# Prompt attention of a decoder step: causal masks added by VectorE in PSUM instead of by mask products on TensorE

## The diff under test

The four mask products of a pair of heads are left out, and the score products close the accumulation and signal the row maximum. VectorE adds a 128 x 128 float32 table of 0 and -1e30 to the last 128 key columns of both heads in PSUM and waits for that before the row maximum. The table is loaded directly as float32, without the wait for the second layer's norm and without the cast to bfloat16 that the table before had.

```diff
--- before.py
+++ after.py
@@ -101,13 +101,7 @@
     cmp_ = np.where((n_r[:, None] == p[None, :] // 16) & (p[None, :] % 16 < 15), 0.0, NEG)
     grp = (g_r[:, None] == np.arange(4)[None, :]).astype(np.float32)
     smp = np.concatenate([new, cmp_, grp], 1).astype(np.float32)
-    causal = np.zeros((2, 64, 2 * P + P), np.float32)
-    r, q, c = np.arange(64)[:, None], p[None, :], np.arange(64)[None, :]
-    causal[:, :, 0:P] = q == r
-    causal[:, :, P:2 * P] = np.where(q < 64, r == 63, (r < 63) & (q - 64 == r))
-    causal[:, :, 2 * P:2 * P + 64] = np.where(c > r, NEG, 0.0)
-    causal[:, :, 2 * P + 64:] = np.where((c > r) | (r == 63), NEG, 0.0)
-    causal = causal.reshape(P, 3 * P)
+    causal = np.where(p[None, :] > p[:, None], np.float32(NEG), np.float32(0.0)).astype(np.float32)
     return {"c_base": base, "c_tril": tril, "c_att": att, "c_smp": smp, "c_causal": causal}
 
 
@@ -258,8 +252,8 @@
 
 
         TC = [at(f"TC{gp}", [P, QT, 8, NC], F32, s_at + gp * 4096) for gp in range(2)]
-        (CA, CBF, GT, CVT, CKT, CVK), e = packed(
-            tmp_at, ("CA", [P, N_CA], F32), ("CBF", [P, 3 * P], BF16), ("GT", [P, QT, 48], F32),
+        (CA, CAUSAL, GT, CVT, CKT, CVK), e = packed(
+            tmp_at, ("CA", [P, N_CA], F32), ("CAUSAL", [P, P], F32), ("GT", [P, QT, 48], F32),
             ("CVT", [P, NCOL], F32), ("CKT", [P, NCOL], F32), ("CVK", [2 * NC, 2, P], F32))
         assert e <= tmp_end, (e, tmp_end)
         (KN, GS, SGT, ST8, QS, QU, OS), e = packed(
@@ -267,7 +261,7 @@
             ("ST8", [P, 96], F32), ("QS", [P, KD, NS], F32), ("QU", [P, KD, NS], F32), ("OS", [P, KD, NS], F32))
         assert e <= 229344, e
         VN = [KVO[0:NS, 512 * b + 768:512 * b + 1024] for b in range(2)]
-        CVS = at("CVS", [P, 2, P], F32, tmp_at + size([P, N_CA], F32) + 768 + size([P, QT, 48], F32))
+        CVS = at("CVS", [P, 2, P], F32, tmp_at + size([P, N_CA], F32) + size([P, P], F32) + size([P, QT, 48], F32))
         PTAB = at("PTAB", [1, 16], I32, s_end - 64)
         COS, SIN = CA[:, C_COS:C_COS + T], CA[:, C_SIN:C_SIN + T]
 
@@ -1173,8 +1167,7 @@
             sp.wait_ge(g_ready.sem, 8 + KF)
             sp.wait_ge(tile_done.sem, U0["in1"])
             sp.dma_start(CA[:, :], a["c_att"]).then_inc(d_ca, 16)
-            sp.wait_ge(rstd_ok.sem, 3)
-            sp.dma_start(SQ[:, 0, 0:3 * P], a["c_causal"]).then_inc(d_ca, 16)
+            sp.dma_start(CAUSAL[:, :], a["c_causal"]).then_inc(d_ca, 16)
             sp.dma_start(PTAB[:, :], a["page_table"].rearrange("n g -> (n g)").rearrange("(o x) -> o x", o=1)
                          ).then_inc(d_pt, 16)
             for e in range(2):
@@ -1465,16 +1458,8 @@
                     pe.wait_ge(exp_done.sem, 4 * (hu - 1) + 2 * jj + 2)
                 for e in range(2):
                     r = slice(e * HD, (e + 1) * HD)
-                    pe.matmul(PG[:, jj, e, 0:n], P0[r, QR[gp * 4 + 2 * jp + jj], i * P:(i + 1) * P],
-                              P0[r, KV_TILE[br] + gp, 0:n],
-                              start=True, stop=False)
-                for x in range(2):
-                    for e in range(2):
-                        r = slice(e * HD, (e + 1) * HD)
-                        mm = pe.matmul(PG[:, jj, e, n - P + x * 64:n - HD + x * 64], CBF[r, x * P:(x + 1) * P],
-                                       CBF[r, 2 * P + x * 64:2 * P + (x + 1) * 64], start=False, stop=x == 1)
-                        if x:
-                            s_done.on(mm)
+                    s_done.on(pe.matmul(PG[:, jj, e, 0:n], P0[r, QR[gp * 4 + 2 * jp + jj], i * P:(i + 1) * P],
+                                        P0[r, KV_TILE[br] + gp, 0:n], start=True, stop=True))
 
             todo = list(range(4 * len(PAIRS)))
 
@@ -1695,9 +1680,6 @@
                 if n == 11:
                     dve.wait_ge(tile_out.sem, U0["inq"] + 2)
                     prompt_ct(dve, 0)
-                if n == 13:
-                    vec.on(dve.tensor_copy(CBF[:, :], SQ[:, 0, 0:3 * P]))
-                    dve.wait_ge(vec.sem, vec.now)
                 if n == 9:
                     dve.wait_ge(rope_ok.sem, 4)
                     for br in range(2):
@@ -1794,6 +1776,8 @@
 
                 n, o = (STEPS[hu][1] + 1) * P, 4 * (hu % 2) + 2 * jj
                 dve.wait_ge(s_done.sem, 4 * hu + 2 * jj + 2)
+                own = PG[:, jj, :, n - P:n]
+                chain(dve.tensor_tensor(own, own, CAUSAL[:, :].unsqueeze(1).to_broadcast([P, 2, P]), ALU.add))
                 nb_ok.on(dve.tensor_reduce(NB[:, o:o + 2], PG[:, jj, :, 0:n], AX.X, ALU.max, negate=True))
 
             def norm(hu, jj):
```

## The computation

```python
def block(i):                      # 128 queries
    qpos = i * QBLOCK + jnp.arange(QBLOCK)
    ...
def nsa_core(q, q_rot, qpos, ck, cv, fetch, wk, wv, wpos, gates, key_len):
    ...
    s = jnp.einsum('bqghd,bgqkd->bghqk', q_rot, k_sel) * SCALE
    smask = (kpos <= qpos[None, None, :, None])[:, :, None]
    p_slc = jax.nn.softmax(jnp.where(smask, s, NEG_INF), axis=-1)
    o_slc = jnp.einsum('bghqk,bgqkd->bqghd', p_slc, v_sel)
    s = jnp.einsum('bqghd,bwgd->bghqw', q_rot, wk) * SCALE
    wmask = (wpos[None, :] >= 0) & (dist >= 0) & (dist < WINDOW)
    p_win = jax.nn.softmax(jnp.where(wmask, s, NEG_INF), axis=-1)
    o_win = jnp.einsum('bghqw,bwgd->bqghd', p_win, wv)
    return gates[..., 0:1] * o_cmp + gates[..., 1:2] * o_slc + gates[..., 2:3] * o_win
```

## The kernel as it stood

| | |
|---|---|
| median of three runs | 1318.75 us (1316.86 to 1318.97) |
| span of the profiled execution | 1315.0 us |
| TensorE busy | 1268.5 us, 96% |
| TensorE weight loads | 1188.0 us, 90% |
| VectorE busy | 722.0 us, 55% |
| ScalarE busy | 648.4 us, 49% |
| GpSimd busy | 812.9 us, 62% |
| share of the chain that ended last: TensorE, VectorE, GpSimd | 24%, 1%, 1% |

### One profiled run, no edit

One profiled execution on the slowest core, in us unless ns is written; L12 is line 12 of the kernel. 1 busy time (PEld: TensorE's weight loads), 2 busy tenths in 40 slices (PEclk: granted clock), 3 DMA queues, 4 the chain that ended last, 5 costly groups with the idle time before them and its releaser, 6 DMA issues. The chain is left out here.

```text
span 1315.0 us, 27442 instructions
## 1 busy us (share of the span) xinstructions
PE 1268.5 (96%) x10530; PEld 1188.0 (90%) x10530; DVE 722.0 (55%) x1215; ACT 648.4 (49%) x1160; POOL 812.9 (62%) x703
## 2 busy tenths in 40 slices
PE   6999999999999999999999998989999999999997
PEld 6999999999999999999987555657999999999997
DVE  5448587777776222221746777654877777761112
ACT  5412367776775333311223566643677767753332
POOL 7435358888888666644411554541588888886662
PEclk8999999999999999999999999999999999999999
DMA  5222223343333333335875042031233433423331
GB/s 185 97 90 72 98 65 98 102 123 98 97 110 86 88 88 88 118 97 147 204 153 105 18 139 70 1 89 33 65 97 106 120 98 97 114 82 90 98 98 65
DMA packets 211067, 127.87 MB, mean 97 GB/s; under 512 B 31868, under 2 KB 206004, under 8 KB 210958
## 3 DMA queue, kind: packets, MB, share of 16 engines
q1 hardware_dynamic: 210958, 126.40, 34.6%
HBM read 117.82 MB, written 5.38 MB: 94 GB/s over the span
## 5 line engine op out<-in xcount | busy, mean ns | idle before, releaser
L2205 POOL TENSOR_TENSOR WL<-WR,WH 128x512 fp32r<-128x512 f32 x236 | 318.6, 1382 | 272.5 <-ACT WH L537 272.5
L477 PE MATMUL PG<-G,WH 128*128 128x260 f32 x1856 | 298.7, 283 | 3.2 <-POOL WL L2205 3.2
L477 PEld LDWEIGHTS PG<-G,WH 128*128 128x128 f32 x1856 | 253.2, 188 | 5.8 <-POOL WL L2205 5.4
L537 ACT ACTIVATE WH<-WR 128x2048 fp32r<-128x2048 f32 x59 | 112.9, 1914 | 285.4 <-PE PG L477 249.7
L477 PE MATMUL PG<-H,WH 128*128 128x260 f32 x1312 | 216.8, 287 | 5.9 <-POOL WL L2205 3.8
L862 PE MATMUL M<-HB,WH 128*128 128x260 f32 x1056 | 196.4, 284 | 3.4 <-DVE TA L912 2.1
L477 PEld LDWEIGHTS PG<-H,WH 128*128 128x128 f32 x1312 | 181.1, 190 | 7.4 <-POOL WL L2205 3.9
L477 PE MATMUL PG<-G,WL 128*128 128x260 f32 x928 | 186.8, 282 | 0.0
L714 POOL TENSOR_TENSOR WL<-WR,WH 128x512 fp32r<-128x512 f32 x132 | 170.2, 1302 | 20.6 <-ACT WH L706 20.6
L862 PEld LDWEIGHTS M<-HB,WH 128*128 128x128 f32 x1056 | 162.4, 188 | 5.4 <-POOL WL L714 3.2
L1345 POOL TENSOR_SCALAR PB<-PB,ST,GT 128x512 f32<-128x512 f32 (+3 forms) x128 | 80.5, 639 | 124.8 <-DVE ST L1803 124.4
(11 more groups left out here) (291 smaller groups left out, 2405.4 us busy)
## 6 DMA issues: line engine op xcount, KB each, us to landing
WR<-in_w_ffn_in SPq DMA_DIRECT2D x88, 512.0 KB, 4.7
WR<-in_w_in SPq DMA_DIRECT2D x32, 512.0 KB, 4.6
WR<-in_w_ffn_out SPq DMA_DIRECT2D x32, 384.0 KB, 4.0
WR<-in_w_ffn_out SPq DMA_DIRECT2D x32, 320.0 KB, 3.3
WR<-in_w_in SPq DMA_DIRECT2D x18, 256.0 KB, 4.0
WR<-in_w_out SPq DMA_DIRECT2D x8, 512.0 KB, 3.9
PST<-in_cache_kv SPq DMA_DIRECT2D x32, 128.0 KB, 2.3
WR<-in_w_out SPq DMA_DIRECT2D x16, 256.0 KB, 5.1
```

The source lines that it names most:

```text
L477: mm = pe.matmul(PG[:, par, hf, 0:HALF], w, x, start=(first and at_k == 0 and n == 0), stop=(last and at_k == nk - 1 and n == 2))
L537: w_hi.on(act.activation(WH[:, b, :], WR[:, b, :], ACT.Copy))
L2205: low = pool.tensor_tensor(WL[:, b, c:c + 512], WR[:, b, c:c + 512], WH[:, b, c:c + 512].bitcast(F32), ALU.subtract)
```

## A guess before measuring

TensorE was taken as the engine with least slack in the prompt's attention, with VectorE becoming level. About 5 us won where TensorE leads, less 3 us lost where VectorE leads, gave 2 us net: 1316.5 us, range 1309 to 1324.

## Measured

The kernel now needs 0.60% more time.

| | before | changed | ratio, 95% interval |
|---|---|---|---|
| first measurement, medians | 1318.86 us | 1324.69 us (1323.87 to 1328.49) | 1.0060 [1.0045, 1.0075] |
| repeated with the experiments | 1316.37 us | 1322.40 us (1320.10 to 1326.15) | 1.0042 [1.0026, 1.0057] |
| span of the first profiled execution | 1315.0 us | 1326.7 us | |
| TensorE busy | 1268.5 us | 1275.9 us | |
| VectorE busy | 722.0 us | 744.6 us | |

What follows compares the result with a forecast made beforehand.

Steps and rivals of the forecast that it cites:

- After 780 us TensorE sets the pace: Prompt's attention after 780 us: TensorE still leads and keeps about half of its share, about 5 us won where it leads.
- The removal frees 10 to 15 us of TensorE's order: Prompt's attention: dropping 64 groups of four mask products, at 0.15 to 0.23 us each, saves TensorE 10 to 15 us.
- An addition costs VectorE 0.45 us with its wait: Prompt's attention: 64 added VectorE additions over 2 x 128 columns, 0.45 us each with the wait, 29 us in all.
- Between 740 and 780 us VectorE leads: Prompt's attention, 740 to 780 us: some 15 additions raise VectorE from 30 to 37 us against TensorE's 33; 3 us lost.
- VectorE waits 32 us for masks: Prompt's attention: VectorE's 32 us of waiting for masks can hold the additions only where they fall in the right place.
- TensorE and VectorE become level: Prompt's attention, about 170 us: VectorE's load becomes 145 us and TensorE's 144 to 149 us.
- No difference outside the stage: Rest of the kernel, outside the prompt's attention: no difference expected.
- The other side: Prompt's attention: VectorE's order limits the whole stage, part of 64 x 0.2 = 13 us exposed, about 1326 us; slower: chance 0.27.

## Review

### Why the prediction was wrong

The prediction was 1316.5 us, range 1309 to 1324, with a faster kernel as the likeliest case. Measured were 1324.69 us against 1318.86 us for the kernel before (+0.60% [0.45, 0.75]), and 1322.40 against 1316.37 us when repeated (+0.42% [0.26, 0.57]). "The stage" is here the time from the first to the last transposes of the probabilities, 155.5 us in the kernel before and 167.2 us in the first profile of the changed one.

**Main cause: the additions stand in VectorE's order ahead of the row maxima and of the copies that TensorE waits for.** With the same work put into the kernel before and nothing removed, the stage grew from 155.5 to 161.2 us at full clock; the four executions were 0.74% [0.52, 0.96] slower, of which falls of the clock in the executions without a profile may be a part. The removal pays back only a third: without the additions and without the mask products the stage took 153.6 us, 1.9 us less, and the time fell by 0.17% [0.05, 0.30]. At full clock the change thus costs 3.9 us: with TensorE's waits filled, the changed kernel's stage was 159.4 us. The changed kernel's executions whose mean clock was 1.000 took 1320.1 us, and those of the kernel before 1315.5 to 1316.2 us.

**Second cause: the granted clock falls in the stage, behind waits of TensorE.** The two profiled executions had two falls and one fall to 1.2 GHz in the stage, 17 and 6.8 us together, and stages of 167.2 and 161.9 us; with TensorE kept busy in two of the waits there was no fall, and 159.4 us. That is 7.8 and 2.5 us on top, so in the first profile the clock is the larger part of the 11.7 us. By the times of all executions it is about half at most: the kernel with the waits filled took 1.0029 times the kernel before [1.0019, 1.0038], the changed kernel 1.0060 [1.0045, 1.0075] and, when repeated, 1.0042 [1.0026, 1.0057], which overlaps. How often the clock falls differs between executions. That the change makes falls more frequent rests on one trace of the kernel before and two of the changed one, and is not shown beyond them.

Point by point:

- *After 780 us TensorE sets the pace, keeps about half of what the removal frees, and about 5 us are won.* This is the step that failed. At full clock (TensorE's waits filled) the changed kernel lost another 1.5 us from the transposes that start at 781 us in the kernel before to the end of the stage. The removal alone won 1.4 us there, and the additions' work alone lost 2.7 us: VectorE's order held TensorE up there too.
- *The removal frees 10 to 15 us of TensorE's order.* This is the mis-sized term under it. The sum was built from 0.15 us from the first mask record to the next operation, and from the record's length, 0.23 us. But the next operation cannot follow the score product at once either: without the masks it comes 0.42 us after the score product's start, with them 0.48 us (128 columns), and 1.06 against 1.11 us (512 columns). A group costs 0.05 to 0.06 us, 64 of them 3 to 4 us. With the removal alone TensorE was busy 3.3 us less in the stage and idle 1.3 us more, and 1.9 us of the gain reached the stage's length.
- *An addition costs VectorE 0.45 us with its wait, 29 us in all.* Right: 0.426 us, and 0.46 us from an addition's start to the maximum behind it (719.29 to 719.75 us).
- *Between 740 and 780 us VectorE leads, and 3 us are lost.* Near: the changed kernel with its waits filled lost 2.1 us between the transposes that start at 740.4 and at 781.4 us in the kernel before. The mechanism, VectorE's order ahead of the maxima and copies, was right; that it ends there was not.
- *VectorE waits 32 us for masks, which can hold the additions where they fall in the right place.* The waits ended with the mask products, but they were mostly waits for the scores: without masks VectorE still waits 21.6 us, ahead of its additions, so its slack and its delays lie in different places.
- *TensorE and VectorE become level, at 145 of 170 us.* Compared were sums of busy time, and TensorE's was taken too low by the mis-sized removal. What set the end were the waits in order: with the additions' work in the kernel before, TensorE's five largest waits grew from 7.6 to 11.6 us, at scores that wait for exponentials and at operations that wait for VectorE's copies.
- *No difference outside the stage.* Nearly right: 442.0 us from the last transposes to the end before, 442.7 after, with a fall of the clock in that stretch.
- *The other side: VectorE becomes the limit of the whole stage, 1326 us.* The side was right, and that the time is near is luck: of the 64 x 0.2 = 13 us (0.45 less 0.2 is 0.25, which makes 16), 5.7 showed at full clock with the additions' work alone; the change as a whole cost 3.9 us at full clock, and the rest of the first profile's 11.7 us was the clock.
- The granted clock had no term. The kernel before showed 1.00 in all stretches of the stage, but also a wait of 1.39 us at the place where it later fell.

### What to carry to other kernels

A small operation in an in-order stream is worth the difference of two pitches, from the operation before it to the one behind it with and without it, and not its own record; look in the same trace for a place where it is absent. Work moved to an engine with idle time can delay what stands behind it in that engine's order, so follow the operations behind it to the engine that sets the end, rather than comparing sums of busy time. Where TensorE waits, look at the granted clock by slices of the stage in more than one execution.

### What the runs showed of the hardware that was not expected

- In the kernel before, one delay of VectorE lengthened a wait of TensorE from 1.39 to 2.51 us; the clock then stayed at 1.2 GHz for 13.6 us, and the stage grew by 7.2 us. The Trainium skill, page "TensorE: Matmul & The Clock Gate", section "What's actually happening", names these two levels, 1.2 and 2.4 GHz, and ties them to how busy TensorE has been; the profiles show both levels and no other.
- The same waits of the changed kernel, 0.79 and 1.87 us in one execution and 0.79 and 1.86 in another, were followed by a fall in the first and not in the second. With the additions' work in the kernel before there was a wait of 1.84 us at that place, and the clock held as well. A wait of 1.38 us behind the prompt's attention, which the change does not touch, was followed by a fall of 3.4 us in the first profile of the changed kernel and by none in that of the kernel before. What decides it was not found.
- Twelve transposes of a constant into an idle PSUM bank, placed in a wait of 1.86 us of the changed kernel, changed neither the span (1321.0 us) nor the stage.
